# An encoder layer with 16 routed experts: when the first gather goes out, who forms the first low part, where the top-8 rounds and the result rows sit

**Trace summary.** How to read it: one execution, slowest core, us unless ns; L and a number is a source line. 1 busy time by engine, 2 the same in 40 slices (tenths; PEclk the granted TensorE clock), 3 DMA queues, 4 the chain that set the end, 5 groups by cost and what they waited for, 6 DMA issues and landing times.

```text
span 2104.7 us, 27243 instructions
## 1 busy us (share of the span) xinstructions
PE 2024.6 (96%) x9878; PEld 1642.9 (78%) x9878; DVE 1658.8 (79%) x1347; ACT 1297.2 (62%) x1137; POOL 200.5 (10%) x117
## 2 busy tenths in 40 slices
PE   6999999999779999999999999999999999999996
PEld 5766767678658888888888888888888888888885
DVE  5433857573658888888888888888888888888887
ACT  4213212452257777777777777777777777777775
POOL 1000312110020101010010101011010101101010
PEclk9999999999879999999999999999999999999998
DMA  7225223414479999999999999999999999999994
GB/s 211 93 103 185 71 73 120 168 38 174 182 271 379 360 390 371 390 374 378 386 374 390 373 389 373 379 385 379 386 375 388 373 385 378 379 384 374 390 371 180
DMA packets 311304, 637.60 MB, mean 303 GB/s; under 512 B 20312, under 2 KB 84184, under 8 KB 309722
## 3 DMA queue, kind: packets, MB, share of 16 engines
q1 hardware_dynamic: 307546, 624.01, 81.1%
q0 software_dynamic: 3712, 12.98, 2.6%
HBM read 610.20 MB, written 26.74 MB: 303 GB/s over the span
## 4 chain that ended last, share of the span: by engine, by line
PE 84%; issue 8%; DVE 5%; DMA 1%; ACT 1%; POOL 0%; SPq 0%; POOLq 0%; DVEq 0%; ACTq 0%
PE bank L940 23%; PE bank L942 23%; PE bank L941 23%; PE bank L658 4%; PE bank L739 3%; PE bank L669 2%; PE bank L749 2%; PE bank L979 1%; DVE ysum_sample L1444 1%; PE bank L793 1%; PE bank L717 1%; DMA w_raw<-in_w_in 1%; PE bank L934 1%; DVE uspec L1444 1%; PE bank L768 1%
## 5 line engine op out<-in xcount | busy, mean ns | idle before, releaser
L1714 DVE TENSOR_TENSOR split_ring<-breg,split_ring 128x2048 fp32r<-128x2048 f32 x525 | 1202.0, 2290 | 176.1 <-ACT split_ring L1258 176.1
L1258 ACT CAST split_ring<-breg 128x2048 fp32r<-128x2048 f32 x525 | 1005.7, 1916 | 378.9 <-PE bank L942 378.9
L940 PE MATMUL bank<-split_ring,xe_split 128*128 128x512 f32 (+1 forms) x1536 | 580.7, 378 | 1.6 <-DVE xe_split L1725 1.6
L942 PE MATMUL bank<-split_ring,xe_split 128*128 128x512 f32 (+1 forms) x1536 | 572.2, 373 | 0.0
L941 PE MATMUL bank<-split_ring,xe_split 128*128 128x512 f32 (+1 forms) x1536 | 571.7, 372 | 0.0
L942 PEld LDWEIGHTS bank<-split_ring,xe_split 128*128 128x128 f32 x1536 | 289.8, 189 | 51.4
L940 PEld LDWEIGHTS bank<-split_ring,xe_split 128*128 128x128 f32 x1536 | 290.2, 189 | 49.5 <-DVE xe_split L1725 1.9
L941 PEld LDWEIGHTS bank<-split_ring,xe_split 128*128 128x128 f32 x1536 | 290.3, 189 | 47.8
L940 PE MATMUL bank<-split_ring,ht_split 128*128 128x512 f32 x704 | 275.9, 392 | 2.4 <-DVE ht_split L1733 1.5
L942 PE MATMUL bank<-split_ring,ht_split 128*128 128x512 f32 x704 | 274.6, 390 | 0.0
L941 PE MATMUL bank<-split_ring,ht_split 128*128 128x512 f32 x704 | 274.0, 389 | 0.0
(11 more groups left out here) (225 smaller groups left out, 1662.3 us busy)
## 6 DMA issues: line engine op xcount, KB each, us to landing
breg<-in_w_down SPq DMA_DIRECT2D x176, 1024.0 KB, 7.4
breg<-in_w_up SPq DMA_DIRECT2D x175, 1024.0 KB, 7.8
breg<-in_w_gate SPq DMA_DIRECT2D x174, 1024.0 KB, 7.3
w_raw<-in_w_in SPq DMA_DIRECT2D x24, 512.0 KB, 4.1
filter_spectra<-kf_out SPq DMA_DIRECT2D x6, 1024.0 KB, 5.5
kf<-filter_spectra SPq DMA_DIRECT2D x6, 1024.0 KB, 6.2
w_out_raw<-in_w_out SPq DMA_DIRECT2D x4, 1024.0 KB, 6.8
bias<-in_attn_bias SPq DMA_DIRECT2D x8, 448.0 KB, 5.9
```

Source lines behind the costliest of these rows:

```text
L940: pe.matmul(out, x_hi, w_hi, start=start, stop=False)
L942: return pe.matmul(out, x_lo, w_hi, start=False, stop=stop)
L1258: act.copy(sp_unit[n % SPLIT_RING][0], raw[slot]).then_inc(hi_done, 1)
L1714: dve.tensor_tensor(sp_unit[s][1], raw[later_place(n, e)[0]], sp_unit[s][0].bitcast(F32), ALU.subtract).then_inc(lo_done, 1)
```

**Old kernel.**

| what | value |
|---|---|
| median of 3 runs (2102.74 to 2105.09) | 2104.87 us |
| profiled execution: own time, span | 2106.48 us, 2104.7 us |
| busy: TensorE, VectorE, ScalarE, GpSimd | 96%, 79%, 62%, 10% |
| chain of waits: share of the experts' three matmul lines (L940, L941, L942) | 69% |
| TensorE busy in 580 to 590, 590 to 600, 620 to 700 | 0.00, 6.22, 80.00 us |
| its granted clock there (1.00 is full speed) | 0.50, 0.50, 1.00 |
| TensorE busy in 2060 to 2070, 2070 to 2080, 2080 to 2090 | 9.33, 9.78, 8.47 us |
| scatter of expert 14: issued, seen complete by GpSimd | 2011.13, 2021.26 us |
| loads of the six result rows: issue to landing, median | 11.1 us |
| GB/s moved in 580 to 590, in 620 to 700 | 380, 373 |

**Reference program.**

```python
x = x + mixed @ w_out[l]
x = x + expert_choice_ffn(rms_norm(x, norm_ffn_g[l]), w_router[l], w_gate[l], w_up[l], w_down[l])
return rms_norm(x, final_g)

def expert_choice_ffn(x, w_router, w_gate, w_up, w_down):
    ...
    affinity = jax.nn.softmax((xt @ w_router).astype(jnp.float32), axis=-1)
    gates, idx = lax.top_k(affinity.T, cap)
    def one_expert(args):
        ids, g, wg, wu, wd = args
        xe = xt[ids]
        hdn = jax.nn.silu(xe @ wg) * (xe @ wu)
        return (hdn @ wd) * g[:, None].astype(x.dtype)
    ye = lax.map(one_expert, (idx, gates, w_gate, w_up, w_down))
    out = jnp.zeros_like(xt).at[idx.reshape(-1)].add(ye.reshape(-1, D))
```

**Change tried.** The first gather no longer stands behind GpSimd's low part: that low part goes to VectorE, so GpSimd's first work after the projection's weights is the gather. SyncE waits for the first gather before it loads units 8 to 12. Of the sample's choosing, the logits of its last tile are moved into the output projection before the fifth tile's first half ends, and the rounds are placed otherwise (0 to 4 in the fifth tile, 5 and 6 in the sixth, where it was 0 to 3 and 4 to 6); the first round of each group reads PSUM itself and not a copy. At the end the result rows are loaded ahead of the load of unit 515, squared at every second unit from 509 on, and two of their six rows are normed at units 523 and 525, where one was normed before the last low part.

```diff
@@ constants
-        FIRST_Y_SQUARE = ALL_UNITS - 8
+        Y_LOADS_AT = ALL_UNITS - 13
+        Y_SQUARE_AT = {ALL_UNITS - 19 + 2 * i: i for i in range(TILES)}
+        Y_SUMS_AT, Y_ROOT_AT = ALL_UNITS - 8, ALL_UNITS - 7
+        Y_ROW_AT = {ALL_UNITS - 5: 0, ALL_UNITS - 3: 1}
@@ SyncE
+            sp.wait_ge(gathered, 16)
             for n in range(EXTRA + 5, ALL_SLOTS - 1):
                 load_unit(n, *unit_at(n))
...
             for n in range(ALL_SLOTS + (EXPERTS - 2) * UNITS_PER_EXPERT, ALL_UNITS):
                 sp.wait_ge(lo_done, raw_before(n) + 1)
+                if n == Y_LOADS_AT:
+                    sp.wait_ge(scattered, 16 * (EXPERTS - 1))
+                    for i in range(TILES):
+                        sp.dma_start(yfin[:, i, :], y_dram[i * P:(i + 1) * P, :]).then_inc(yfin_in[i], 16)
                 load_unit(n, *unit_at(n))
-
-            sp.wait_ge(scattered, 16 * (EXPERTS - 1))
-            for i in range(TILES):
-                sp.dma_start(yfin[:, i, :], y_dram[i * P:(i + 1) * P, :]).then_inc(yfin_in[i], 16)
@@ TensorE
+                early = (p, half) == (S_TILES, 0)
                 for k in range(KD):
-                    if k == KD // 2 and (p, half) == (S_TILES, 1):
+                    if k == 2 and (p, half) == (S_TILES, 1):
                         turn_affinities(1)
-                    if k == KD // 2 and (half == 1 or p >= 1):
+                    if p == 1 and half == 0 and k in (1, 4):
+                        turn_x(0, k // 4)
+                    if k == (2 if early else KD // 2) and (half == 1 and p >= 1 or p >= 2):
                         turn_x(p - 1 + half, 1 - half)
+                    if k == KD - 2 and early:
+                        logits(p - 1, range(KD))
...
-                if p >= 1:
-                    logits(p - 1)
+                if p >= 1 and p != S_TILES:
+                    logits(p - 1, range(KD))
...
+            logits(TILES - 1, range(KD // 2))
             turn_x(TILES - 1, 1)
-            logits(TILES - 1)
+            logits(TILES - 1, range(KD // 2, KD))
@@ ScalarE, last expert
-                            i_row = e * UNITS_PER_EXPERT + n + SPLIT_RING - FIRST_Y_SQUARE if last else -1
-                            if 0 <= i_row < TILES:
+                            unit = e * UNITS_PER_EXPERT + n + SPLIT_RING if last else -1
+                            if unit in Y_SQUARE_AT:
+                                i_row = Y_SQUARE_AT[unit]
                                 act.wait_ge(yfin_in[i_row], 16)
                                 square_sum(yfin[:, i_row, :], N_FIN + i_row, fin_junk)
...
-                            if last and after == CHUNKS - 1:
+                            if last and e * UNITS_PER_EXPERT + n + SPLIT_RING - 1 == Y_ROOT_AT:
                                 take_root(16, N_FIN, TILES)
...
+            act.activation(root[:, N_LAST + 1:N_LAST + 2], msq[:, N_FIN:N_FIN + 1], ACT.Sqrt)
@@ VectorE, choosing
+                    left = affT[g]
                     if n == 0:
                         dve.wait_ge(affT_mm, 2 - g)
-                        step(dve.tensor_copy(affT[g], bank[1 - g][0:EXPERTS, 0:GROUP_LEN[g]]))
+                        left = bank[1 - g][0:EXPERTS, 0:GROUP_LEN[g]]
...
-                    choose(1, (0, 1))
+                    choose(1, (0, 1, 2))
                 if p == TILES - 1:
-                    choose(1, (4, 5))
+                    choose(1, (5, 6))
                 residual(p, 1)
                 if p == S_TILES:
-                    choose(1, (2,))
+                    choose(1, (3,))
                 if p == TILES - 1:
                     last_x_columns()
-                    choose(1, (6,))
                 mean_square(N_FFN + p, 1, D, N_FFN + p + 1)
-                if p == S_TILES:
-                    choose(1, (3,))
...
                 normed(uv[:, tile, :], x[:, tile, W:D], N_FFN + p, gbc[:, W:D], xn_row)
+                if p == S_TILES:
+                    choose(1, (4,))
@@ VectorE, last expert and tail
-                            if last and e * UNITS_PER_EXPERT + n + SPLIT_RING == ALL_UNITS - 2:
+                            unit = e * UNITS_PER_EXPERT + n + SPLIT_RING if last else -1
+                            if unit == Y_SUMS_AT:
                                 mean_square(N_FIN, TILES, D, N_FIN + TILES)
+                            if unit == min(Y_ROW_AT):
+                                inverse_root(16, N_FIN, TILES)
+                                dve.wait_ge(gain_in, 80)
+                            if unit in Y_ROW_AT:
+                                final_row(Y_ROW_AT[unit])
...
-                            if last and after == CHUNKS - 1:
-                                inverse_root(16, N_FIN, TILES)
-                                dve.wait_ge(gain_in, 80)
-                                final_row(0)
...
-            dve.wait_ge(lo_done, 1)
             dve.wait_ge(spare_zero, 1)
-            for n in range(1, SPLIT_RING):
+            for n in range(SPLIT_RING):
                 lo_part(n, 0)
...
-            final_row(1)
-            final_row(2)
+            for i in range(len(Y_ROW_AT), TILES - 1):
+                final_row(i)
...
             for half in range(2):
-                final_row(3 + half)
                 dve.wait_ge(half_mm, half + 1)
@@ GpSimd
-            pool.wait_ge(hi_done, 1)
-            pool.tensor_tensor(sp_unit[0][1], raw[raw_place(0)[0]], sp_unit[0][0].bitcast(F32),
-                               ALU.subtract).then_inc(lo_done, 1)
```

More of the change, by code:

```diff
@@ L871, in turn_x, with logits @@
                 turn_four(x[:, ORDER_OF_TILES[p], half * W:(half + 1) * W], 2 + half).then_inc(x_turned, 1)
-            def logits(p):
+            def logits(p, ks):
                 tile = ORDER_OF_TILES[p]
                 pe.wait_ge(router_gain, 1)
-                pe.wait_ge(x_left, p + 1)
-                pe.wait_ge(x_right, p + 1)
-                for k in range(KD):
+                if ks[0] == 0:
+                    pe.wait_ge(x_left, p + 1)
+                if ks[-1] == KD - 1:
+                    pe.wait_ge(x_right, p + 1)
+                for k in ks:
                     mm = pe.matmul(bank[7 - group_of(tile)][:, tile * EXPERTS:(tile + 1) * EXPERTS], xT[p % 2][:, k, :],
                                    wrt[:, k, :], start=(k == 0), stop=(k == KD - 1))
-                mm.then_inc(logit_mm, 1)
+                if ks[-1] == KD - 1:
+                    mm.then_inc(logit_mm, 1)
             def turn_affinities(g):
@@ L1649, in choose @@
                 for n in rounds:
+                    left = affT[g]
                     if n == 0:
                         dve.wait_ge(affT_mm, 2 - g)
-                        step(dve.tensor_copy(affT[g], bank[1 - g][0:EXPERTS, 0:GROUP_LEN[g]]))
+                        left = bank[1 - g][0:EXPERTS, 0:GROUP_LEN[g]]
                     at8 = slice(first + 8 * n, first + 8 * n + 8)
-                    step(dve.max(vals[:, at8], affT[g]))
-                    step(dve.max_index(idxu[:, at8], vals[:, at8], affT[g]))
+                    step(dve.max(vals[:, at8], left))
+                    step(dve.max_index(idxu[:, at8], vals[:, at8], left))
                     if 8 * n + 8 < cap:
-                        step(dve.match_replace(affT[g], vals[:, at8], affT[g], -1.0))
+                        step(dve.match_replace(affT[g], vals[:, at8], left, -1.0))
             def residual(p, half):
```

**Effect.** New time over old: 0.9941, so faster.

The changed kernel takes 2091.76 us (median of 4 runs, 2089.86 to 2093.5) against 2104.86 (4 runs): ratio 0.9941, 95% interval 0.9925 to 0.9956, so 13 us less, with 9 to 16 inside the interval. The profiled execution took 2093.11 us, span 2091.3, which is 13.4 less than the span before.

The account below looks back on a forecast made before the run. The prediction took the expert matmuls as gapless, so only their start and end could gain: 7 us at the start, 1 from the routing and 2.5 at the end, 10.5 us, from 2104.9 to 2094.4 us, range 2090.0 to 2099.5.

Parts of the forecast that it names:

- the first gather's way to the experts: At the experts' start, the gather goes out earlier and the first expert matmul comes near 588 instead of 595.32, 7 us earlier.
- VectorE begin its low parts: At the experts' start, three low parts of 2.29 us each on VectorE, behind the spare columns' memset, about 579.8 to 586.7.
- The gather itself: At the experts' start, the gather goes out at about 579 and, with five loads held back, lands near 582.
- The step that failed: Expert matmuls follow one another without a gap, so the change can act only at their start and their end.
- The routing's rounds: On the routing's tail, moving a round of three 0.67 us passes away brings 1 us with the two copies saved.
- The end: At the kernel's end, one final row less in the tail and low parts without their ScalarE wait save 2.5 us together.
- One final row less in the tail: At the kernel's end, one final row of 1.2 us leaves the tail.
- The other 1.3: At the kernel's end, low parts that waited 0.55 us for ScalarE, busy with squares, lose that wait; part of 2.5 us.
- The feared starvation: Near the end, result rows before 13 weight loads and the scatter wait starve TensorE by 15 us; 2110 us, slower 0.04.

**Why the prediction was right, and which of its steps was wrong.**

The time fell from 2104.9 to 2091.8 us; the forecast was 2094.4, in a range of 2090.0 to 2099.5. The sum was 2.6 us short, because one saving was left out and three were counted somewhat too high. That it came so near is partly luck: the missing 4 us and some 2 us counted too much partly offset each other.

- **The main cause: the first gather's way to the experts, 6.2 of 13 us.** From the ready routing table (the row numbers of every expert's tokens, in SBUF) to the first expert matmul it took 16.74 us and takes 10.51. Forecast were 7 us, by the gather going out ahead of GpSimd's 4.5 us low part, landing sooner without the weight loads beside it, and VectorE's low parts then setting the start. Each step was shown. With the gather first alone the stretch was 11.73 us, and the gather, 7.5 us long among the loads, was still last. With the loads held back alone it was 13.46; the gather took 4.2 us but went out late. With both it was 10.50, and VectorE was last. The two alone would add up to 8.3 us and together give 6.2, since the later of two branches sets the start.
- **What was too high in it.** I let VectorE begin its low parts 1.2 us behind the table; it began 2.8 behind, because GpSimd took 1.07 us to start the gather, 1.18 to issue it and 0.53 to clear the spare columns for which VectorE waits. VectorE stands idle 2.45 us there, which makes it the likely next limit; no run moves the clearing. The gathered tokens were ready for VectorE at 580.66 and its low parts ended at 582.78, so an earlier clearing could bring at most some 2 us, an estimate from these two rows. The gather itself took 4.3 us and not the 3 forecast, which cost nothing, since it was no longer last.
- **The step that failed: that the change can act only at the experts' start and end, with 1 us from the routing.** The table came 4.3 us earlier, counted from the first projection matmul. The prediction has no term for the transposes of the first residual tile, which the change moves to a later place in the projection. There, 94 us ahead of the table, TensorE had stopped 2.35 us for the first residual; the matmuls behind the stop then ran at a granted clock of 0.5, 1.6 us longer. With those transposes put back in the changed kernel the time rose from 2091.76 to 2095.42 us. About 4 us, the second largest saving, was missing.
- **The routing's rounds.** Forecast 1 us with the copies saved; compared across kernels that differ in nothing else ahead of the table, about 0.4 (from the first projection matmul to the table 106.26 us against 106.62 to 106.70, and 103.74 against 104.17). The argument fits the traces: VectorE's wait for TensorE ahead of the residual beside the moved logits grew from 2.06 to 3.89 us, and most of the round that was moved away is given back.
- **The end.** Forecast 2.5 us, shown by the traces 1.7: from VectorE's first low part behind the first expert matmul to the store of the last expert's rows, the six profiled kernels with the old end need 1494.4 to 1494.7 us, the two with the new one 1492.7 and 1492.9. One final row less in the tail gives the 1.2 us as forecast. The other 1.3, from low parts that would wait no more for ScalarE, came to about 0.5: TensorE's waits for VectorE from 2040 on fell from 2.4 to 1.7 us only. Two of ScalarE's table loads (ACT_TABLE_LOAD, 1.28 us each), for the root and back to the SiLU, now stand between high parts, where one did, and VectorE waits 1.51 us for ScalarE behind the first. By run times this part cannot be told: with the old end put back the changed kernel took 2092.17 us against 2091.76.
- **The feared starvation did not come.** SyncE stood some 2.7 us for the scatter in front of the result rows (the low part that frees it ended at 2006.73, the loads went out at 2009.47), and TensorE has, from 2040 on, no wait for a weight unit beyond one of 0.2 us.

The marks add up to 6.2 (the gather's way), 4.3 (3.9 to 4.1 of the transposes, 0.4 of the rounds) and 1.7 (the end), 12.2 us, within the measured interval of 9 to 16. The profile before was also 1.0 us late ahead of everything that is changed, which no run explains beyond the spread of 2.4 us at that mark over eight profiles.

**What to carry to other kernels.**

When two branches meet, price the shorter one too: a saving on the last branch is worth only the distance to the next, and one ahead of the meeting only what both branches take over. Before saying where a change can act, read the bottleneck engine's own waits in every stage that the diff touches, the early ones as well; a moved line that looks like tidying here carried nearly a third of the gain. Where single runs scatter by as much as an effect, measure it between marks inside the trace, across all kernels that share the stretch.

**What the runs showed of the hardware.**

- A gather of 96 rows of 4 KB, issued by GpSimd, took 7.5 to 8.1 us from issue to landing while weight loads of SyncE's queue were in flight (in the kernel before, with the transposes moved alone and with the gather put first alone), and 4.1 to 4.5 us with five of those loads held back. The profile has the two in different queues (the gather in software_dynamic, the loads in hardware_dynamic), not in the same ones, as the prediction says. The Trainium skill, "DMA: Bandwidth & Descriptors", section "Queues, rings and completion order", says that each DMA engine serves the queue rows that have work in turn, packet by packet; the traces agree in so far as the gather slows down and does not wait for the loads ahead of it to end: with the gather put first alone it had landed at 584.05, and loads issued before went on at 388 GB/s to 589.
- A stop of TensorE of 2.3 us in the projection was followed by matmuls at the lower clock level (granted clock 0.5, 1.2 GHz) in all five profiles of kernels that have the stop, some 1.6 us lost each time; in the three kernels without it the matmuls at that place ran at full speed. Another slow stretch of that size, in the first 24 projection matmuls, came in three profiles of eight (7.34 us) and not in the others (5.7), whatever the kernel: the same code can lose 1.6 us in one execution and not in the next.
- GpSimd's low part of 128x2048 took 4.51 us, VectorE's 2.29. A one-column copy by GpSimd took 2.2 us while VectorE formed low parts and 0.18 behind them; with the gather first alone the timeline of GpSimd reads

```profile
578.45 2.18 POOL L1859 COPY xreg<-xreg 96x1 f32 x1
580.59 2.25 POOL L1860 COPY xreg<-xreg 96x1 uint32 x1
585.76 0.18 POOL L1864 COPY xreg<-xreg 96x1 uint32 x1 [2.93 <-PE bank L934]
```

The Trainium skill, "SBUF — State Buffer", section "SBUF: two separate sides", says that the two engines hold a port pair exclusively for a whole instruction, a VectorE operation with two SBUF inputs against a GpSimd operation that reads SBUF; the 2.2 us, about one low part, agree.
